# Decay exponents of an SSD block: four heads per matmul, with cumulative sums as moving rows read from a scratch

## The chip, the cores and the metric

The kernel runs on the 8 cores of one Trainium2 chip, each core on its own element of a batch of 8. The time is the device time of the slowest core, in microseconds (us); the median of the runs counts. PE is TensorE, DVE VectorE, ACT ScalarE, POOL GpSimd, and SP the engine that issues most transfers.

## What is computed

One layer of a backbone block: modulation, a projection, an SSD (a chunked linear scan in both directions) beside a Fourier mix, an output projection, and a gated feed-forward net. The change touches the SSD alone. Of the reference, for one direction:

```python
a_cs = jnp.cumsum(aq, axis=2)                         # within a chunk of 128 tokens
st = jnp.einsum('bcsgn,bcsgr,bcsgrp->bcgrpn', Bq, jnp.exp(a_end[:, :, None] - a_cs), xq)
h_fin, h_in = lax.scan(step, h0, ...)                 # state at the start of each chunk
seg = a_cs[:, :, :, None] - a_cs[:, :, None]
decay = jnp.exp(jnp.where(lower, seg, -jnp.inf))
scores = jnp.einsum('bcqgn,bcsgn->bcqsg', Cq, Bq)
y_diag = jnp.einsum('bcqsg,bcqsgr,bcsgrp->bcqgrp', scores, decay, xq)
y_off = jnp.einsum('bcqgn,bcgrpn,bcqgr->bcqgrp', Cq, h_in, jnp.exp(a_cs))
y = y_diag + y_off                                    # both directions are added, then
y = rms_norm((y + xs * d_skip) * silu(z), g_ssd)      # 12 heads of 64, 4 groups of 3 heads
```

There are 12 heads a direction, so 24 arrays of 128 x 128 exponents `seg` a chunk, masked to a triangle, and 16 chunks of output (2 chunks of context stand ahead of them).

## The kernel before

Every operation is recorded in program order with the tiles it reads and writes (`S.add`), and each engine runs its own list in that order; waits come from the tiles. So the order of the code is the order on each engine. A PSUM bank counts as written by whoever reads it: a bank is used by one after the other. `barrier` makes all engines wait for everything, transfers included.

The stages are: constants (POOL builds masks and, in `Sel`, a selection of heads; then it issues the loads of w_ada), modulation, input projection, convolution, the Fourier mix, preparation of the SSD (cumulative sums; `acsT_hl` and `uT_hl` hold the cumulative sums and the logarithm of the step minus them, transposed, in 48 rows: 24 heads as the high part and 24 as the low part of a bf16 pair), transposes of x, the backward pass over the states (L823 to L834), the loop over the 16 output chunks (L957 to L966), the output projection and the feed-forward net.

In the loop a chunk has these parts. `head(cc)`: the state copied to bf16 (ACT, L887), four score matmuls into bank SC (L889), the exponents of head groups 0 and 1, the products with the incoming states of both directions (L898), their scaling on DVE (L902), and the sum of both on POOL (L910). `tail2a(cc - 1)`: transposes of the gate into bank TR (L938), the product with it on DVE (L940), then on ACT a square, a logarithm, an exponential and a scaling (L941 to L947). `body(cc)`: for each of the four groups the multiply of decay and scores on DVE (L868) and nine output matmuls (L875, L878), with, between them, the exponents of groups 2 and 3, the transposes of B into bank TR (`st_a`, L791) with their copy on ACT (L635) and a product on DVE (L794), the transposes of the scaled output (`tail2b`, L953) with their copy on ACT (L635), and the update of the state (`st_b`: matmuls L803, POOL L808, two adds L812). At its end DVE adds the output banks (L927, L929).

The exponents of one group and direction are a mask matmul of 384 columns (L844) and, for each of three heads, one matmul that adds the cumulative sums (L848: `Sel` stationary, the sums moving) and one that adds the other term (L851: `uT_hl` stationary, `Sel` moving), each of 48 rows and 128 columns. Forward goes to bank EF, backward to bank EB; ACT takes the exponential of 384 columns (L859).

## Time and profile before

| | us |
|---|---|
| median of 3 runs (1709.37 to 1729.29) | 1711.22 |
| span of the profiled execution, slowest core | 1706.7 |
| busy PE / DVE / ACT / POOL | 1287.7 / 545.1 / 434.9 / 185.6 |
| share of the chain that ended last: PE / DVE / DMA / ACT | 64% / 11% / 11% / 5% |
| of it L848, L844, L851 (exponents) | 3%, 3%, 2% |

The busy times are sums over stages with different limits. The strips of the page cut the span into 40 slices of 42.7 us; PEclk there is the clock that TensorE was granted, in tenths of 2.4 GHz. A busy PE includes pipeline ends, so a row's duration is longer than the distance between two starts.

### The profile page before, as it was taken

The page shows a single profiled execution, that of the slowest core. Times are in us where ns is not written, and L with a number is a line of the kernel's source. Part 1 is how long each engine was busy: PE and PEld are TensorE (multiplying, and loading weights), DVE is VectorE, ACT ScalarE, POOL GpSimd, SP SyncE. Part 2 cuts the span into 40 slices and gives each one's busy share as a digit, 9 for nine tenths or more (in the row PEclk, how much of TensorE's full clock was granted, in tenths as well). Part 3 has the DMA queues.
Part 4 walks back from the last instruction along what each step waited for, and adds up shares of the span by engine and source line. Part 5 has one row for each costly group of instructions (what it writes and reads, how often), then busy time and mean ns, then how long its engine had stood idle before and what let it go on. Part 6 is the DMA issues. An engine that isn't in the chain of part 4 may idle for free.

```text
span 1706.7 us, 22543 instructions; the slowest of 8 cores (1684.7 to 1706.7 us)
## 1 busy us (share of the span) xinstructions
PE 1287.7 (75%) x6850; PEld 678.5 (40%) x6930; DVE 545.1 (32%) x921; ACT 434.9 (25%) x850; POOL 185.6 (11%) x188
## 2 busy tenths in 40 slices
PE   2470499999977763677777772774999995999993
PEld 1150344444422552455555551332444432444431
DVE  1020622333310048544444441663212014112014
ACT  0004322222220134244443441563111012111012
POOL 4100011000000000222221220000111110111110
PEclk9655599999999875555555555896999998999997
DMA  8938732222127300000000003224556347557343
GB/s 139 153 56 222 239 31 26 20 20 20 8 78 212 112 1 1 1 1 1 1 1 1 1 2 74 86 75 62 74 75 90 47 63 160 75 75 91 46 64 109
DMA packets 119874, 111.48 MB, mean 65 GB/s; under 512 B 32456, under 2 KB 101320, under 8 KB 119754
## 3 DMA queue, kind: packets, MB, share of 16 engines
q0 software_dynamic: 95168, 55.11, 25.8%
q1 hardware_dynamic: 24588, 54.93, 10.3%
q8 instruction: 58, 0.95, 0.2%
q14 instruction: 60, 0.49, 0.1%
HBM read 156.73 MB, written 8.39 MB: 97 GB/s over the span
## 4 chain that ended last, share of the span: by engine, by line
PE 64%; DVE 11%; DMA 11%; issue 6%; ACT 5%; POOL 1%; DVEq 1%; SPq 0%; ACTq 0%; POOLq 0%
PE ps L564 10%; PE ps L1097 9%; PE ps L1102 9%; PE ps L1119 9%; PE ps L602 5%; DMA arena<-w_ada 5%; PE ps L848 3%; PE ps L844 3%; DMA arena<-dfts 2%; PE ps L851 2%; PE ps L997 2%; DVE arena L868 2%; DVE arena L812 2%; DMA arena<-x 2%; PE ps L875 1%
## 5 line engine op out<-in xcount | busy, mean ns | idle before, releaser
L1097 PE MATMUL ps<-arena 128*128 128x512 bf16 x690 | 168.3, 385 | 27.9 <-ACT arena L1106 13.3
L564 PE MATMUL ps<-arena 128*128 128x512 bf16 (+3 forms) x832 | 182.7, 366 | 1.8 <-ACT arena L580 0.4
L1102 PE MATMUL ps<-arena 128*128 128x512 bf16 x690 | 165.9, 381 | 4.4 <-DVE arena L1137 3.6
L1119 PE MATMUL ps<-arena 128*128 128x512 bf16 x690 | 159.5, 387 | 6.7 <-DVE arena L1130 5.3
L1107 DVE TENSOR_TENSOR arena<-arena,ps 128x512 bf16<-128x512 bf16 x88 | 60.4, 687 | 253.6 <-PE ps L1102 235.5
L564 PEld LDWEIGHTS ps<-arena 128*128 128x128 bf16 (+1 forms) x856 | 83.5, 98 | 91.6 <-issue 4.6
L1106 ACT ACTIVATE arena<-ps 128x512 bf16<-128x512 f32 x88 | 52.4, 597 | 242.4 <-PE ps L1097 239.2
L1097 PEld LDWEIGHTS ps<-arena 128*128 128x128 bf16 x704 | 69.2, 99 | 112.7 <-issue 31.9
L1119 PEld LDWEIGHTS ps<-arena 128*128 128x128 bf16 x704 | 69.5, 99 | 96.3 <-issue 18.0
L1102 PEld LDWEIGHTS ps<-arena 128*128 128x128 bf16 x704 | 69.1, 98 | 88.5 <-issue 6.9
L875 PE MATMUL ps<-arena 128*128 128x64 bf16 x384 | 43.7, 237 | 72.2 <-DVE arena L868 72.2
L602 PE MATMUL ps<-arena 128*128 128x512 bf16 x392 | 94.9, 380 | 0.0
L851 PE MATMUL ps<-arena 48*128 48x128 bf16 x384 | 94.4, 311 | 0.0
L859 ACT ACTIVATE arena<-ps 128x384 bf16<-128x384 f32 x128 | 62.6, 490 | 116.1 <-PE ps L851 97.5
L848 PE MATMUL ps<-arena 48*128 48x128 bf16 x384 | 91.1, 302 | 0.0
L635 ACT ACTIVATE arena<-ps 128x512 bf16<-128x512 bf16 (+3 forms) x75 | 50.8, 679 | 140.6 <-PE ps L676 72.6
L997 PE MATMUL ps<-arena 128*128 128x512 bf16 x248 | 66.0, 423 | 24.5 <-DVE arena L988 23.6
L868 DVE TENSOR_TENSOR arena<-arena,ps 128x384 bf16<-128x384 bf16 x128 | 70.5, 551 | 24.8 <-ACT arena L859 10.0
L383 PE MATMUL ps<-arena 128*2 128x512 bf16 x96 | 37.7, 563 | 50.8 <-DMA arena<-w_ada 50.8
L606 ACT ACTIVATE arena<-ps,arena 128x512 bf16<-128x512 f32 x56 | 38.5, 687 | 135.2 <-PE ps L602 135.2
L598 DVE CAST arena<-ps 128x512 bf16<-128x512 f32 x56 | 38.8, 694 | 106.2 <-PE ps L564 70.1
L875 PEld LDWEIGHTS ps<-arena 128*128 128x128 bf16 x384 | 32.6, 127 | 88.1 <-issue 88.1
(170 smaller groups left out, 1686.2 us busy)
## 6 DMA issues: line engine op xcount, KB each, us to landing
arena<-x SPq DMA_DIRECT2D x48, 512.0 KB, 4.8
arena<-w_ada POOLq DMA_DIRECT2D x12, 1024.0 KB, 29.6
arena<-w_gate POOLq DMA_DIRECT2D x22, 512.0 KB, 5.8
arena<-w_up POOLq DMA_DIRECT2D x22, 512.0 KB, 7.7
arena<-w_down POOLq DMA_DIRECT2D x44, 256.0 KB, 4.3
arena<-dftc SPq DMA_DIRECT2D x32, 256.0 KB, 4.2
arena<-dfts SPq DMA_DIRECT2D x32, 256.0 KB, 4.5
out<-arena SPq DMA_DIRECT2D x16, 512.0 KB, 2.7
```

Source lines behind the costliest of these rows:

```text
L564: S.add('pe', lambda e, k=k, pa=pa, sl=sl, wc=wc, ntok=ntok, rhs_of=rhs_of: e.matmul(PB(pa)[0:wc, 0:ntok], lhsT=wst[sl][:, k, 0:wc], rhs=r ...
L602: S.add('pe', lambda e, k=k, pbb=pbb, dsl=dsl, pl=pl: e.matmul(PB(pbb).rearrange("p (r w) -> p r w", r=8), lhsT=dg[dsl][:, k, :], rhs=pl[: ...
L848: S.add('pe', lambda e, bank=bank, hh=hh, hd=hd, cc=cc: e.matmul(PB(bank)[:, hh * 128:(hh + 1) * 128], lhsT=Sel[0:48, hd, :], rhs=acsT_hl[ ...
L851: S.add('pe', lambda e, bank=bank, hh=hh, hd=hd, cc=cc: e.matmul(PB(bank)[:, hh * 128:(hh + 1) * 128], lhsT=uT_hl[0:48, cc * 128:(cc + 1) ...
L859: S.add('act', lambda e, bank=bank, d=d, esl=esl: e.activation(out=E_s[d][esl].rearrange("p a b -> p (a b)"), in_=PB(bank)[:, 0:384], func ...
L868: S.add('dve', lambda e, esl=esl, g=g, d=d: e.tensor_tensor(out=Wd[d][esl], in0=E_s[d][esl], in1=bc_mid(PB(SC)[:, g * 128:(g + 1) * 128], ...
L875: S.add('pe', lambda e, esl=esl, hh=hh, h=h, yb=yb, yc=yc, cc=cc, d=d: e.matmul(PB(yb)[:, yc:yc + 64], lhsT=Wd[d][esl][:, hh, :], rhs=x_to ...
L997: S.add('pe', lambda e, nh=nh, k=k, lt=lt, ob=ob: e.matmul(PB(ob[nh]), lhsT=lt, rhs=wout[:, k, nh * 512:(nh + 1) * 512], start=(k == 0), s ...
L1097: S.add('pe', lambda e, k=k, sl=sl, gb=gb, tok0=tok0, fi=fi: e.matmul(PB(gb), lhsT=wgs[sl][:, k, fi * 128:(fi + 1) * 128], rhs=h2T[:, k, t ...
L1102: S.add('pe', lambda e, k=k, sl=sl, ub=ub, tok0=tok0, fi=fi: e.matmul(PB(ub), lhsT=wus[sl][:, k, fi * 128:(fi + 1) * 128], rhs=h2T[:, k, t ...
L1107: S.add('dve', lambda e, tg=tg, ub=ub, fc=fc: e.tensor_tensor(out=hT[:, fc, tg * 512:(tg + 1) * 512], in0=sg[tg], in1=PB(ub), op=ALU.mult) ...
L1119: S.add('pe', lambda e, fc=fc, sl=sl, t=t, fi=fi: e.matmul(PB(t), lhsT=hT[:, fc, t * 128:(t + 1) * 128], rhs=wds[sl][:, fi, :], start=(fc ...
```

## The change

The exponents are made in blocks of four heads of one direction, three blocks a direction. A block is a mask matmul of 512 columns (L854) and one matmul (L856) of 50 rows and 512 columns. Its stationary side is `uT_hl` of the chunk with two more rows of ones. Its moving side is a tile `R`: in rows 0 to 47 the old selection of heads, in rows 48 and 49 the high and the low cumulative sums of this chunk, all heads side by side. These two rows come by a transfer on SP from a scratch in DRAM, to which all sums are stored once ahead of the x transposes (L739). There are two `R`; a chunk's rows are asked in the head of the chunk before (`ld_rows`). The blocks alternate between the banks EF and EB, each followed by an exponential of 512 columns (L859). All forward blocks stand in `head` ahead of the first L898, all backward blocks between the two. The multiply takes all 12 heads of a direction at once (L863, 1,536 elements), forward in `head`, backward at the start of `body`.

In `body` the B transposes then stand ahead of the output matmuls, and the state update ahead of the last six heads. `Sel` is gone from the constants; two masks are a third wider; POOL builds `R` in the SSD preparation. To make room, `hB` shares t1's place, `junky` yn's, and some tiles lie elsewhere.

```diff
-        def E_mm(cc, g):
...
-                    S.add('pe', lambda e, bank=bank, hh=hh, hd=hd, cc=cc: e.matmul(
-                        PB(bank)[:, hh * 128:(hh + 1) * 128], lhsT=Sel[0:48, hd, :], rhs=acsT_hl[0:48, cc * 128:(cc + 1) * 128],
-                        start=False, stop=False), reads=[], writes=[('ps', bank)])
-                    S.add('pe', lambda e, bank=bank, hh=hh, hd=hd, cc=cc: e.matmul(
-                        PB(bank)[:, hh * 128:(hh + 1) * 128], lhsT=uT_hl[0:48, cc * 128:(cc + 1) * 128], rhs=Sel[0:48, hd, :],
-                        start=False, stop=(hh == 2)), reads=[], writes=[('ps', bank)])
...
+        S.add('pool', lambda e: e.memset(uT_hl, 1.0), writes=['hlUT'])
...
+        S.add('sp', lambda e: e.dma_start(out=rows_d, in_=acsT_hl[0:48, :]), reads=['hlAT'], writes=['rows_d'], dma='rows_d')
+        for r in range(2):
+            S.add('pool', lambda e, r=r: e.memset(R[r], 0.0), writes=[('R', r)])
+            for c0 in (0, -24):
+                S.add('pool', lambda e, r=r, c0=c0: e.affine_select(out=R[r], in_=R[r], compare_op=ALU.not_equal, fill=1.0,
+                                                                    base=c0, pattern=[[-1, 24], [0, 128]], channel_multiplier=1),
...
+        def ld_rows(cc):
+            r = cc % 2
+            S.add('sp', lambda e, r=r, cc=cc: e.dma_start(
+                out=R[r][48:50, :, :], in_=rows_d.rearrange("(a h) t -> a h t", a=2)[:, :, cc * 128:(cc + 1) * 128]),
+                  reads=['rows_d'], writes=[('R', r)], dma=('R', r))
+
+        def E_block(cc, d, b):
+            bank = (EF, EB)[(3 * d + b) % 2]
+            r = cc % 2
+            mk = maskF4 if d == 0 else maskB4
+            h0 = 12 * d + 4 * b
+            S.add('pe', lambda e: e.matmul(PB(bank), lhsT=ident, rhs=mk.rearrange("p a b -> p (a b)"), start=True, stop=False),
+                  reads=[], writes=[('ps', bank)])
+            S.add('pe', lambda e: e.matmul(PB(bank), lhsT=uT_hl[0:50, cc * 128:(cc + 1) * 128],
+                                           rhs=R[r][0:50, h0:h0 + 4, :].rearrange("p a b -> p (a b)"), start=False, stop=True),
+                  reads=[('R', r)], writes=[('ps', bank)])
+            S.add('act', lambda e: e.activation(out=E_s[d][:, 4 * b:4 * b + 4, :].rearrange("p a b -> p (a b)"), in_=PB(bank), func=AF.Exp),
+                  reads=[('ps', bank)], writes=[('E_s', d, b)])
+
+        def W_mul(d):
+            S.add('dve', lambda e: e.tensor_tensor(
+                out=Wd[d].rearrange("p (g r) q -> p g r q", g=4), in0=E_s[d].rearrange("p (g r) q -> p g r q", g=4),
+                in1=PB(SC).rearrange("p (g o q) -> p g o q", g=4, o=1).to_broadcast([128, 4, 3, 128]), op=ALU.mult),
...
+            for b in range(3):
+                E_block(cc, 0, b)
+            if cc + 1 < NCH:
+                ld_rows(cc + 1)
...
                 if d == 0:
-                    E_mm(cc, 1)
-                    E_exp(1)
+                    W_mul(0)
+                    for b in range(3):
+                        E_block(cc, 1, b)
...
+            W_mul(1)
+            slot_f = st_a(cc, 0)
             W_y(cc, 0)
-            E_mm(cc, 2)
-            E_exp(2)
-            slot_f = st_a(cc, 0)
             W_y(cc, 1)
             if mid_hook is not None:
                 mid_hook()
-            E_mm(cc, 3)
-            E_exp(3)
+            st_b(cc, 0, hF, 'hF', slot_f)
             W_y(cc, 2)
-            st_b(cc, 0, hF, 'hF', slot_f)
             W_y(cc, 3)
```

How the rows of each engine stand now. First PE at the start of a chunk, in `head`; ps1 is SC, ps2 and ps3 are EF and EB, ps6 the first bank of the state products. Before (L848 and L851 stand three times in a row each time):

```order
L889 MATMUL ps1<-arena 128x128 x4
L844 MATMUL ps2<-arena 128x384
L848 MATMUL ps2<-arena 128x128
L851 MATMUL ps2<-arena 128x128
L844 MATMUL ps3<-arena 128x384
L848 MATMUL ps3<-arena 128x128
L851 MATMUL ps3<-arena 128x128
L898 MATMUL ps6<-arena 128x192 x2
```

Now, at the same place:

```order
L887 MATMUL ps1<-arena 128x128 x4
L854 MATMUL ps2<-arena 128x512
L856 MATMUL ps2<-arena 128x512
L854 MATMUL ps3<-arena 128x512
L856 MATMUL ps3<-arena 128x512
L898 MATMUL ps6<-arena 128x192 x2
```

Three blocks of two matmuls stand where two groups of seven stood (the third goes to ps2 again, like the first); three more stand behind this L898, and none in `body`.

Second, DVE from the adds of the output banks of one chunk to those of the next. Before:

```order
L927 TENSOR_TENSOR arena<-ps,arena 128x512
L929 TENSOR_TENSOR arena<-ps,arena 128x256
L902 TENSOR_TENSOR arena<-ps,arena 128x384 x4
L940 TENSOR_TENSOR arena<-arena,ps 128x768
L868 TENSOR_TENSOR arena<-arena,ps 128x384 x2
L794 TENSOR_TENSOR arena<-arena 128x768
L868 TENSOR_TENSOR arena<-arena,ps 128x384 x4
L812 TENSOR_TENSOR arena<-ps,arena 128x384 x2
```

Now (L925 and L927 are the adds, L938 the gate's product, L797 the old L794, L815 the old L812):

```order
L925 TENSOR_TENSOR arena<-ps,arena 128x512
L927 TENSOR_TENSOR arena<-ps,arena 128x256
L902 TENSOR_TENSOR arena<-ps,arena 128x384 x2
L863 TENSOR_TENSOR arena<-arena,ps 128x1536
L902 TENSOR_TENSOR arena<-ps,arena 128x384 x2
L938 TENSOR_TENSOR arena<-arena,ps 128x768
L863 TENSOR_TENSOR arena<-arena,ps 128x1536
L797 TENSOR_TENSOR arena<-arena 128x768
L815 TENSOR_TENSOR arena<-ps,arena 128x384 x2
```

One multiply has moved between the two pairs of L902, the other follows the gate's product, and none stands behind the state adds any more (before, two more L868 followed L812 ahead of the next L927).

Third, ACT over the same stretch. Before:

```order
L887 ACTIVATE arena<-arena 128x768
L859 ACTIVATE arena<-ps 128x384 x4
L941 ACTIVATE arena<-arena 128x768
L943 ACTIVATE arena<-arena 128x1
L945 ACTIVATE arena<-arena 128x1
L947 ACTIVATE arena<-arena 128x768
L859 ACTIVATE arena<-ps 128x384 x2
L635 ACTIVATE arena<-ps 128x512
L635 ACTIVATE arena<-ps 128x768
```

Now (L630 is the copy that was L635):

```order
L885 ACTIVATE arena<-arena 128x768
L859 ACTIVATE arena<-ps 128x512 x6
L939 ACTIVATE arena<-arena 128x768
L941 ACTIVATE arena<-arena 128x1
L943 ACTIVATE arena<-arena 128x1
L945 ACTIVATE arena<-arena 128x768
L630 ACTIVATE arena<-ps 128x512
L630 ACTIVATE arena<-ps 128x768
```

All six exponentials stand ahead of the square; the copy of the B transposes (128x512) directly follows the scaling.

## Rows read from the trace of the kernel before

**Rows 1.** The page's strip of granted TensorE clock, 40 slices of 42.7 us, in tenths

```profile
PEclk9655599999999875555555555896999998999997
```

**Rows 2.** One line on DVE, once a chunk: durations in ns, first and last start

```profile
L927 DVE TENSOR_TENSOR arena<-ps,arena x16: 681/682/683, 715.9 to 1032.6; 128x512 f32<-128x512 f32 x16
```

**Rows 3.** Busy us by engine (instructions), PEclk, DMA share, GB/s, one chunk's stretch

```profile
861.00:882.00 21.00, 16.16 (x126) 10.63 (x125) 10.25 (x18) 8.54 (x16) 4.04 (x2) 0.50 0.01 2
```

**Rows 4.** Waits between 696 and 1040 us: who for whom, us in total, times, longest

```profile
PE ps L875 <- DVE arena L868: 72.2, 64, 2.3
```

**Rows 5.** Timeline of one exponent group: start, duration in us, engine, line [idle before]

```profile
844.68 0.50 PE L844 MATMUL ps<-arena 128*128 128x384 bf16 x1
...
845.11 0.10 PEld L848 LDWEIGHTS ps<-arena 48*128 48x128 bf16 x1 [0.33 <-issue]
...
845.62 0.31 PE L851 MATMUL ps<-arena 48*128 48x128 bf16 x1
...
845.86 0.82 PE L898 MATMUL ps<-arena 128*128 128x192 bf16 x4
846.03 0.49 ACT L859 ACTIVATE arena<-ps 128x384 bf16<-128x384 f32 x1 [0.70 <-PE ps L851]
```

**Rows 6.** Costliest groups: line, engine, shapes, count | busy us, mean ns | idle before

```profile
L1106 ACT ACTIVATE arena<-ps 128x512 bf16<-128x512 f32 x88 | 52.4, 597 | 242.4 <-PE ps L1097 239.2
...
L868 DVE TENSOR_TENSOR arena<-arena,ps 128x384 bf16<-128x384 bf16 x128 | 70.5, 551 | 24.8 <-ACT arena L859 10.0
```

**Rows 7.** Timeline from the second state products to the transposes of the scaled output

```profile
848.88 0.82 PE L898 MATMUL ps<-arena 128*128 128x192 bf16 x4
...
849.49 0.56 DVE L902 TENSOR_TENSOR arena<-ps,arena 128x384 f32<-128x384 f32 x1 [1.73 <-PE ps L898]
...
850.22 0.56 DVE L902 TENSOR_TENSOR arena<-ps,arena 128x384 f32<-128x384 f32 x1 [0.17 <-DVE arena L902]
850.69 0.94 DVE L940 TENSOR_TENSOR arena<-arena,ps 128x768 f32<-128x768 f32 x1
...
851.73 0.84 ACT L941 ACTIVATE arena<-arena 128x768 bf16<-128x768 f32 x1 [2.20 <-DVE arena L940]
...
852.69 2.27 POOL L808 TENSOR_TENSOR arena<-arena 128x768 f32<-128x768 f32 x1
...
853.44 0.94 ACT L947 ACTIVATE arena<-arena 128x768 bf16<-128x768 f32 x1
...
856.38 0.60 ACT L635 ACTIVATE arena<-ps 128x512 bf16<-128x512 bf16 x1
...
857.13 0.80 PE L953 MATMUL ps<-arena 128*128 128x128 bf16 x6 [0.36 <-ACT arena L635]
```

**Rows 8.** Timeline of POOL at the program's start and ahead of the loop's stage

```profile
5.81 2.66 POOL L315 MEMSET arena<- 128x3072 bf16 x1
...
11.77 2.92 POOL L318 TENSOR_SCALAR_AFFINE_SELECT arena<-arena 128x3072 bf16<-128x3072 bf16 x1 [0.19 <-POOL arena L316]
...
16.10 4.56 POOL L379 DMA_DIRECT2D arena<-w_ada  x5 [0.26 <-issue]
...
632.19 0.74 POOL L782 MEMSET arena<- 128x768 f32 x1 [186.91 <-SPq L100]
```

**Rows 9.** Busy us at the start, columns as in Rows 3 (DMA share is second last)

```profile
14.00:16.00 2.00, 2.00 (x11) 2.00 (x11) 1.57 (x4) 0.00 (x0) 1.58 (x5) 1.00 0.98 285
...
17.00:18.00 1.00, 0.30 (x2) 0.21 (x2) 0.79 (x3) 0.00 (x0) 1.00 (x2) 1.00 0.31 80
```

**Rows 10.** Busy us ahead of the loop's stage, columns as in Rows 3

```profile
614.00:616.00 2.00, 2.00 (x22) 1.90 (x20) 1.07 (x2) 0.51 (x1) 0.00 (x0) 0.50 0.00 0
616.00:618.00 2.00, 1.78 (x27) 1.50 (x25) 0.88 (x2) 0.80 (x2) 0.00 (x0) 0.94 0.00 0
```

**Rows 11.** DMA issues: tile, queue, count, KB each, us to landing

```profile
arena<-g_post_ffn SPq DMA_DIRECT2D x1, 512.0 KB, 10.0
```

More of the change, by code:

```diff
@@ L693, in build_nc @@
         eaend = MD.alloc([NCH, 24], F32)
-        acsT_hl = MD.alloc([NCH * 128], BF16)
         uT_hl = MD.alloc([NCH * 128], BF16)
+        R = [MD.alloc([24, 128], BF16) for _ in range(2)]
         mark_f = MD.top
@@ L855, in E_exp @@
-        def E_exp(g):
-            esl = g % 2
-            for d in range(2):
-                bank = EF if d == 0 else EB
-                S.add('act', lambda e, bank=bank, d=d, esl=esl: e.activation(
-                    out=E_s[d][esl].rearrange("p a b -> p (a b)"), in_=PB(bank)[:, 0:384], func=AF.Exp),
-                      reads=[('ps', bank)], writes=[('E_s', d, esl)])
-        Wd = [Wt, Es]
-        def W_y(cc, g):
-            esl = g % 2
-            for d in range(2):
-                S.add('dve', lambda e, esl=esl, g=g, d=d: e.tensor_tensor(
-                    out=Wd[d][esl], in0=E_s[d][esl], in1=bc_mid(PB(SC)[:, g * 128:(g + 1) * 128], 3), op=ALU.mult),
-                      reads=[('E_s', d, esl), ('ps', SC)], writes=[('Wd', d, esl)])
+        def ld_rows(cc):
[3 more added lines that the diff above has]
+                  reads=['rows_d'], writes=[('R', r)], dma=('R', r))
@@ L874, in W_y @@
                 for d in range(2):
[L875 to L877 removed]
+                    S.add('pe', lambda e, h=h, yb=yb, yc=yc, cc=cc, d=d: e.matmul(
+                        PB(yb)[:, yc:yc + 64], lhsT=Wd[d][:, h, :], rhs=x_tok[:, cc, h * 64:(h + 1) * 64],
+                        start=(d == 0), stop=False), reads=[('Wd', d)], writes=[('ps', yb)])
                 S.add('pe', lambda e, h=h, yb=yb, yc=yc, cc=cc: e.matmul(
```

62 lines of the change are left out of this document (24 added, 38 removed).

## The prediction

> **What bounds the kernel now.** The strip of TensorE's clock on the page comes first [rows 1]. It is at a half (0.5, the 1.2 GHz level) from slice 16 to slice 25 of 40, some 640 to 1067 us, and at or near full speed in the long stages around them. Most of that stretch is the loop over 16 chunks of the SSD output, and the change is there. Next the view of one line that runs once a chunk: the 16 L927 start between 715.9 and 1032.6 us, so a chunk takes 316.7 / 15 = 21.1 us [rows 2]. The busy time of one such stretch follows [rows 3]: PE 16.2 of 21 us at granted clock 0.50, DVE 10.3, ACT 8.5, POOL 4.0, DMA almost nothing. So PE is first, and it is not always busy. The waits of the loop say what ends its idle time: 72.2 us, nearly all of it, go to L875 waiting for the multiply L868 on DVE [rows 4], 4.5 us a chunk. Of the 21.1 us then about 16.6 are matmuls that stream one after another, and a matmul less in that stream is time less.
>
> What the stream costs is read from the timeline [rows 5]. One exponent group (mask L844, then L848 and L851 three times) runs from 844.68 to 845.86 us: 1.18 us. Five starts of 128 columns lie between 845.11 and 845.62, 0.10 us each: 0.83 ns a column, the 1.2 GHz level. The mask's 384 columns are 0.32, but its successor starts 0.43 after it: 0.11 us are lost, with the weight load before it idle on "issue". After the last L851 0.24 go by, 0.13 more than its columns. So each change between 128 and 48 rows costs 0.11 to 0.13 us. A chunk has 8 such groups: 9.4 us.
>
> **The change, part by part.** *Exponents on PE.* 56 matmuls (9,216 columns) become 12 (6,144): six blocks of a mask of 512 columns and one matmul of 50 rows and 512 columns. A block is 2 x 0.427 plus the two changes of row count, 0.24: 1.10 us rounded up; six are 6.6 instead of 9.4. No row shows a 50-row matmul of 512 columns; the bounds are a block without pauses, 0.85, and the old group's 1.18. I take 1.10, since the neighbours (128 and 48 rows) are of this very kind.
>
> The Trainium skill (TensorE: Matmul & The Clock Gate, Part 2) says that a weight load is pulled ahead of running matmuls when the row groups don't conflict or it goes to the background buffer. By that rule the block is 0.85 us and the total 24 us lower; the idle 0.33 us before L848's load [rows 5] speaks against it here.
>
> *The chunk, walked through.* DVE and ACT work moves too, so I follow one chunk from the first score matmul (time 0), all on rows. PE: scores 0.43, three blocks to 3.73, L898 (4 x 192 columns, 0.64) to 4.37, three blocks to 7.67, second L898 from there. A block writes a bank that was read two blocks ago: exp starts 0.30 us after its matmul's columns end [rows 5] and takes 0.60 at 512 columns [rows 6], so the bank is free 0.15 us before it is wanted, with nothing lost. From the second L898 the old latencies hold [rows 7]: L902 0.61 later (8.28), its second half 0.73 on (9.01), L940 0.47 on (9.48), the square on ACT 1.04 on (10.52), the scaling L947 1.71 on (12.23), 0.94 long (13.17). Behind it on ACT stands the copy of the B transposes, 0.60 (13.84); 0.15 after that the six transposes L953 may use the bank (13.99). They take 0.64, the state matmuls 0.64, the last 18 output matmuls 0.96: 16.23. The next chunk's scores follow at once. Single steps differ between chunks by a tenth or two; I take 16.35.
>
> The rest has to fit beside this. The multiply of 1,536 elements: 0.55 us for 384 [rows 6], 0.68 for 512 [rows 2], 0.94 for 768 [rows 7], so about 1.0 ns an element and 1.75 us. The first one runs on DVE from 5.7 (after the first L902 pair) to 7.45, and L902 wants DVE at 8.28: 0.8 us to spare. The second runs behind L940, 10.4 to 12.1; the first 18 output matmuls then take 12.25 to 13.2, again 0.8 us before 13.99. Bounds: nothing gained below 1.75, since it is off the path; above, the slowest rate of any elementwise row, POOL's 2.27 us for 768 [rows 7], that is 4.5 us, which makes the chunk 20.2. DVE's own rows all read 1.0 ns, so I take 1.75. POOL: L808, behind L910, starts 2.47 us after the second L902 [rows 7], at 11.5, and ends at 13.8; the state adds want it at 15.2. Past these 1.4 us a later POOL is a later chunk.
>
> PE thus still waits 3.7 us a chunk, in three places: 8.95 to 10.6 (B transposes, for L940's bank), 11.0 to 12.25 (multiply), 13.2 to 14.0 (copy behind the scaling on ACT). The stall L868 -> L875 behind the state adds goes; the one behind L940 stays.
>
> Gain: 21.1 - 16.35 = 4.75 us a chunk, 16 chunks: **76 us**.
>
> *Rows from the scratch.* A load of 12 KB waits on SP only for the last block of the chunk two before its own, which ends at 7.7 of that chunk, and is wanted at 0.9 of its own, some 25 us later. Nothing else stands on SP's queue there, and the DMA engines are idle [rows 3]. The longest landing of a load on SP's queue, 10.0 us for 512 KB [rows 11], would be hidden. It costs nothing; without that cover each us beyond 25 is a us per chunk. The store of the rows (221 KB) is issued as soon as the copies of their transposes end, ahead of the 108 transposes of x and their copies, and only the barrier behind these waits for it. I count it at nothing; if it landed after them, the barrier would be later by the difference, once.
>
> *POOL.* Two memsets and four selects of 3,072 elements move from the program's start (one memset, two selects, from 5.81 to 14.69 us, 8.9 us there [rows 8]) to the stage before the loop, about 20 us with the new memset; POOL stood idle for 187 us before 632 us [rows 8]. Nothing is lost. At the start w_ada's loads, which POOL issues behind them, go out at about 7.8 instead of 16.1 us (the wider masks take some tenths). Yet the DMA engines are busy with other loads in that time, 0.98 at 14 to 16 us, and free only at its end, 0.31 at 17 to 18 [rows 9]. What w_ada's loads take earlier the others get later. So not 8.3 us are gained but the free share, about **2 us** (bounds 0 and 8.3).
>
> The shared buffers (hB in t1, junky in yn) add waits on work that ended many us before: nothing.
>
> Sum: 78 us of the profiled span 1706.7, so 1628.7. That execution lies 4.5 us under the median of 1711.2 us; on the median's scale **1633 us**, 4.6% faster.
>
> **The rivals.** *The clock rises.* In the stage before, PE runs transposes of 128 rows back to back (22 in two us) and the clock goes from 0.50 to 0.94 within 614 to 618 us [rows 10]. The new head of a chunk has 8.9 us of matmuls without a wait, half of the exponent columns with 128 rows. For it speaks that; against it that PE streams from 844.68 to past 848.88 us in the old loop [rows 5, 7], as it does in every chunk, and the loop reads 0.50 throughout [rows 1, 3]. If the whole loop ran at 2.4 GHz, a block would be limited by its bank's turn, 0.86 us: the head ends some 2.4 us sooner and the tail's matmuls save 1.1, 3.5 us a chunk, 56 us: 1577. If it holds in half the loop, 1605.
>
> The Trainium skill (TensorE: Matmul & The Clock Gate, Part 1) says that the throttled clock is the default and sustained matmul activity releases it; by that the loop would go this way, the trace agrees at 614 to 618 us and disagrees in the old loop.
>
> *The multiply becomes the bound, with less gain.* Were one multiply d us, the chunk is 11.2 + 2d once d passes 2.6. At POOL's rate (4.5) the gain is 0.9 us a chunk: 1695. *The same on the other side:* from d = 4.95 nothing is left, and at d = 6.0 (3.9 ns an element) the chunk is 2.1 us longer than now: 1743. The 128 L868 at 0.55 us [rows 6], which read the same bank with the same repeated operand, speak against both.
>
> *The change does little, since PE's time isn't the end.* This needs the waits to grow by what the matmuls lose. The walk leaves 3.7 us of PE waits against 4.5 before, so the loss would have to sit in an operation that I have no row for, and that is again the multiply; it is counted there.
>
> **How the numbers follow.** Forecast 0.72, with 1609 to 1650 as its own range (a block of 0.85 or 1.18: 24 us less or 8 more; the start at 0 or 8.3; some us of noise). The clock 0.13 (1577 to 1605). A slower multiply 0.12, half of it between 1650 and 1677 and half within 2%. Slower 0.03. The range 1600 to 1660 leaves out most of the clock's case and the multiply's above 1660: 0.10 and 0.10. 2% is 34 us, about what a measurement of this kernel can tell from no change: faster 0.72 + 0.13 + 0.06 = 0.91, same 0.06, slower 0.03.
>
> **What would show it.** A chunk (the line that adds the first output bank) 16.2 to 16.5 us apart; the new block 1.1 us from mask to mask at clock 0.50; the 1,536-element multiply at 1.75 us; PE's longest waits those for L938 and for the multiply behind it; no wait for the row loads; w_ada's first load asked at about 8 us, and the end of its phase only 2 us earlier. Wrong would be a granted clock above 0.5 in the loop, a block near 0.85, or a multiply over 2.6 us.

## The result, and the profile after

The change makes the kernel faster by 6.6%: the ratio of its runs to those of the kernel before is 0.9335, with a 95% interval of 0.9294 to 0.9377. The medians are 1604.06 us now and 1712.98 us for the kernel before beside it. (Medians here take in executions in which one die ran at a lower clock; the ratios, and the times given for b_moving and a_mask32, leave them out.) On the time of 1711.22 the ratio is 1597 us. The forecast was 1633 and its range began at 1600: the direction was right and the loop is where the time went, the size was too small, and the result lies just under the range.

| | before | after |
|---|---|---|
| span of the profiled execution, slowest core | 1706.7 us | 1592.8 us |
| busy PE / DVE / ACT / POOL | 1287.7 / 545.1 / 434.9 / 185.6 | 1192.3 / 540.0 / 427.1 / 184.5 |
| a chunk of the loop | 21.1 us | 13.74 us |
| the same, as the prediction walked it | | 16.35 us |

The strip of the clock on the page of after, and the line that adds the first output bank, once a chunk (columns: duration in ns, least, median and most; first and last start), answer to [rows 1, 2]:

```profile
PEclk9555579999999977557777759969999998999996
L925 DVE TENSOR_TENSOR arena<-ps,arena x16: 679/681/681, 712.4 to 918.5; 128x512 f32<-128x512 f32 x16
```

A chunk is 206.1 / 15 = 13.74 us, 2.6 us shorter than the walk. The strip tells why: slices 19 to 23, which lie within the loop, read 7 where the loop read 5. The views by windows answer to [rows 3], first two stretches of the first chunk, then a mean of the loop, then two microseconds at a time over one later chunk (columns: busy time of PE, PEld, DVE, ACT and POOL, then the granted clock, DMA share, GB/s):

```profile
702.00:704.00 2.00, 2.00 (x5) 0.35 (x4) 1.83 (x3) 0.60 (x1) 0.00 (x0) 0.50 0.00 0
704.00:706.00 2.00, 2.00 (x11) 1.09 (x11) 1.07 (x2) 1.19 (x2) 0.00 (x0) 0.50 0.00 0
760.00:820.00 60.00, 39.58 (x344) 25.40 (x342) 45.61 (x54) 34.74 (x62) 16.19 (x10) 0.74 0.01 2
...
780.00:782.00 2.00, 2.00 (x28) 1.96 (x27) 1.08 (x3) 0.81 (x1) 0.00 (x0) 0.50 0.03 8
782.00:784.00 2.00, 1.80 (x10) 0.58 (x7) 1.06 (x3) 1.83 (x3) 0.00 (x0) 0.98 0.00 0
...
786.00:788.00 2.00, 1.47 (x12) 0.86 (x12) 2.00 (x3) 1.22 (x3) 0.00 (x0) 1.00 0.00 0
788.00:790.00 2.00, 0.11 (x2) 0.14 (x3) 1.83 (x4) 0.10 (x1) 0.97 (x1) 0.73 0.03 6
790.00:792.00 2.00, 0.98 (x14) 0.79 (x13) 2.00 (x2) 1.72 (x5) 2.00 (x2) 0.50 0.00 0
```

In the first chunk the clock is 0.50, on this core and on the seven others. From the second chunk's head on it is at 1.00 (the 2.4 GHz level) in the head of each chunk, 782 to 788 us here, and back at 0.50 by 790 us (14 or 15 rises in 16 chunks on each of the eight cores). What PE did before each turn is read from its timeline (columns: start, duration, engine, line, operation, shape; in brackets idle time and who ended it):

```profile
702.88 0.61 PE L854 MATMUL ps<-arena 128*128 128x512 bf16 x1
703.42 0.61 PE L856 MATMUL ps<-arena 50*128 50x512 bf16 x1
703.96 0.61 PE L854 MATMUL ps<-arena 128*128 128x512 bf16 x1
...
779.52 0.80 PE L951 MATMUL ps<-arena 128*128 128x128 bf16 x6 [0.55 <-ACT arena L630]
780.11 0.85 PE L806 MATMUL ps<-arena 128*128 128x192 bf16 x4
...
781.73 0.56 PE L887 MATMUL ps<-arena 128*128 128x128 bf16 x4
782.13 0.38 PE L854 MATMUL ps<-arena 128*128 128x512 bf16 x1
...
782.76 0.39 PE L854 MATMUL ps<-arena 128*128 128x512 bf16 x1
...
786.79 0.50 PE L898 MATMUL ps<-arena 128*128 128x192 bf16 x4
...
789.89 0.59 PE L794 MATMUL ps<-arena 128*128 128x128 bf16 x4 [2.26 <-DVE arena L938]
...
795.38 0.56 PE L887 MATMUL ps<-arena 128*128 128x128 bf16 x4
```

A block is 703.96 - 702.88 = 1.08 us at 0.50 and 782.76 - 782.13 = 0.63 at 1.00. Before the rise PE had worked through output matmuls, transposes, state matmuls, output matmuls and scores, all over 128 rows, with one pause of 0.55. Before the fall it waited for the gate's product: the wait is 2.26 us long and the fall lies within it (0.73 in the window from 788 to 790 us). The waits of the loop (700 to 940 us; total, times, longest) answer to [rows 4]:

```profile
PE ps L794 <- DVE arena L938: 34.4, 15, 2.6
...
PE ps L873 <- DVE arena L863: 18.0, 16, 2.4
...
PE ps L951 <- ACT arena L630: 8.2, 15, 0.6
...
PE ps L854 <- ACT arena L859: 6.8, 29, 1.0
```

PE waits about 4 us a chunk, in the three places of the walk: for L938's bank, for the multiply, and for the copy behind the scaling. A fourth, small one is new: 0.2 us twice a chunk for an exponential, as the blocks of the faster head overtake ACT. No wait names the row loads. The multiply stands on the page's list of costliest groups:

```profile
L863 DVE TENSOR_TENSOR arena<-arena,ps 128x1536 bf16<-128x1536 bf16 x32 | 55.9, 1746 | 0.0
```

### The profile page after: what moved, and what is told of

Its sections match the earlier page's. It is cut to its first block, busy times and chain, and to the rows that moved or that the text cites. A ratio compares the mean times of both kernels' runs of the same rounds, so it can differ in the third digit from the quotient of the medians.

```text
span 1592.8 us, 20799 instructions; the slowest of 8 cores (1571.4 to 1592.8 us)
## 1 busy us (share of the span) xinstructions
PE 1192.3 (75%) x6226; PEld 603.0 (38%) x6226; DVE 540.0 (34%) x825; ACT 427.1 (27%) x818; POOL 184.5 (12%) x192
## 4 chain that ended last, share of the span: by engine, by line
PE 60%; DVE 12%; DMA 12%; ACT 7%; issue 7%; POOL 1%; DVEq 1%; SPq 0%; ACTq 0%; POOLq 0%
PE ps L559 11%; PE ps L1096 10%; PE ps L1101 9%; PE ps L1118 9%; PE ps L597 5%; DMA arena<-w_ada 5%; DVE arena L863 3%; DMA arena<-dfts 3%; PE ps L996 2%; DMA arena<-x 2%; DVE arena L815 2%; ACT arena L630 1%; DMA arena<-w_out 1%; DVE arena L902 1%; PE ps L407 1%
## 5 line engine op out<-in xcount | busy, mean ns | idle before, releaser
L559 PE MATMUL ps<-arena 128*128 128x512 bf16 (+2 forms) x856 | 185.6, 366 | 0.4 <-ACT arena L575 0.4
L1105 ACT ACTIVATE arena<-ps 128x512 bf16<-128x512 f32 x88 | 52.4, 597 | 243.0 <-PE ps L1096 239.9
L1096 PEld LDWEIGHTS ps<-arena 128*128 128x128 bf16 x704 | 69.2, 99 | 112.2 <-issue 31.5
L1118 PEld LDWEIGHTS ps<-arena 128*128 128x128 bf16 x704 | 69.5, 99 | 96.6 <-issue 18.2
L1101 PEld LDWEIGHTS ps<-arena 128*128 128x128 bf16 x704 | 69.2, 98 | 88.7 <-issue 7.3
L630 ACT ACTIVATE arena<-ps 128x512 bf16<-128x512 bf16 (+3 forms) x75 | 50.6, 675 | 138.3 <-PE ps L671 70.8
L378 PE MATMUL ps<-arena 128*2 128x512 bf16 x96 | 41.4, 608 | 44.0 <-DMA arena<-w_ada 44.0
L482 PE MATMUL ps<-arena 128*128 128x128 bf16 x144 | 18.1, 306 | 65.6 <-DVE arena L476 65.4
L1086 POOL DMA_DIRECT2D arena<-w_gate x22 | 19.3, 876 | 377.2 <-PE ps L1101 242.8
L859 ACT ACTIVATE arena<-ps 128x512 bf16<-128x512 f32 x96 | 57.0, 596 | 19.8 <-PE ps L856 18.4
L1124 ACT ACTIVATE arena<-ps 128x512 bf16<-128x512 f32 x32 | 18.8, 589 | 154.3 <-PE ps L1118 152.4
L806 PE MATMUL ps<-arena 128*128 128x192 bf16 x144 | 29.0, 354 | 40.9 <-ACT arena L835 30.7
L863 DVE TENSOR_TENSOR arena<-arena,ps 128x1536 bf16<-128x1536 bf16 x32 | 55.9, 1746 | 0.0
```

The lines of the kernel that those rows point to most:

```text
L378: S.add('pe', lambda e, k=k, sl=sl, pb=pb: e.matmul(PB(pb)[0:2, :], lhsT=scT[:, k, :], rhs=wa[sl][:, k, :], start=(k == 0), stop=(k == 7)) ...
L559: S.add('pe', lambda e, k=k, pa=pa, sl=sl, wc=wc, ntok=ntok, rhs_of=rhs_of: e.matmul(PB(pa)[0:wc, 0:ntok], lhsT=wst[sl][:, k, 0:wc], rhs=r ...
L630: S.add('act', lambda e: e.activation(out=out_ap, in_=in_ap, func=AF.Identity), reads=rkeys, writes=wkeys)
L859: S.add('act', lambda e: e.activation(out=E_s[d][:, 4 * b:4 * b + 4, :].rearrange("p a b -> p (a b)"), in_=PB(bank), func=AF.Exp), reads=[ ...
L863: S.add('dve', lambda e: e.tensor_tensor(out=Wd[d].rearrange("p (g r) q -> p g r q", g=4), in0=E_s[d].rearrange("p (g r) q -> p g r q", g= ...
L1096: S.add('pe', lambda e, k=k, sl=sl, gb=gb, tok0=tok0, fi=fi: e.matmul(PB(gb), lhsT=wgs[sl][:, k, fi * 128:(fi + 1) * 128], rhs=h2T[:, k, t ...
```

## The experiments

The prediction's losing rival, that the clock rises, is what happened. So the question is what raises it. Three causes were put up. A: matmuls over all 128 rows raise it, and those over 48 do not. B: the longer matmuls of the blocks raise it. C: the new order of the work raises it, whatever rows its matmuls have. The first four kernels change one thing each.

**Rows alone (b_rows128).** The kernel before, in its old order and with all its old matmuls, whose 48-row operands are read over 128 rows. Rows 48 to 127 are zeros, so the sums are the same.

```diff
-   lhsT=Sel[0:48, hd, :], rhs=acsT_hl[0:48, cc * 128:(cc + 1) * 128]
+   lhsT=Sel[:, hd, :], rhs=acsT_hl[:, cc * 128:(cc + 1) * 128]
-   lhsT=uT_hl[0:48, cc * 128:(cc + 1) * 128], rhs=Sel[0:48, hd, :]
+   lhsT=uT_hl[:, cc * 128:(cc + 1) * 128], rhs=Sel[:, hd, :]
```

> The kernel before, with the exponent matmuls L848 and L851 given 128 rows (80 of them zeros) instead of 48: same columns, same order, same waits, same result. Theory A (rows: the clock rises when matmuls that use all 128 rows stream nearly without pause): the granted clock leaves 0.50 in the loop, chunk 16 to 18 us, total 1630 to 1660. Theory B (the clock rose because of 512-column matmuls) and theory C (it rose because the changed chunk has longer stretches without a wait): clock stays 0.50; only the pauses at changes of row count go (8 groups x 0.22 us), chunk 19.3 us, total about 1683.

Measured: 1622.99 us, ratio 0.9502 [0.9469, 0.9535]. The line once a chunk, a window of the loop, and the starts of one exponent group at the lower clock:

```profile
L929 DVE TENSOR_TENSOR arena<-ps,arena x16: 681/683/685, 714.4 to 948.6; 128x512 f32<-128x512 f32 x16
760.00:820.00 60.00, 36.97 (x514) 30.48 (x512) 41.04 (x72) 32.79 (x65) 16.15 (x8) 0.94 0.01 2
801.24 0.51 PE L846 MATMUL ps<-arena 128*128 128x384 bf16 x1
...
802.18 0.52 PE L846 MATMUL ps<-arena 128*128 128x384 bf16 x1
```

A chunk is 234.2 / 15 = 15.6 us, and the granted clock is 0.94 in this window, and 0.87 from the first L929 to the last, where it was 0.50. No matmul is gone, none is longer, nothing is in another place: of the three only A forecast a rise, and its 16 to 18 us a chunk and 1630 to 1660 us were still too cautious. The group also went from 1.18 us [rows 5] to 802.18 - 801.24 = 0.94, with no pause where the row count used to change. Eight groups make that 1.9 us of the 5.5 gained a chunk; the rest goes with the clock. So pauses went together with rows here; a_mask32 below parts the two.

**Moving rows alone (b_moving).** The blocks' second matmul (50 rows, moving cumulative sums), but for groups of three heads and in the old order; exponentials of 384 and multiplies of 384 as before.

```diff
-   (mask of 384, then per head two matmuls of 48 rows and 128 columns)
+   PB(bank)[:, 0:384], lhsT=uT_hl[0:50, cc * 128:(cc + 1) * 128],
+   rhs=R[r][0:50, h0:h0 + 3, :], start=False, stop=True
```

> The moving rows alone: the old order and the old groups of three heads and 384 columns, but one 50-row matmul of 384 columns in place of six of 128. A group is 0.32 + 0.32 + 0.24 = 0.88 us instead of 1.18, 2.4 us less a chunk. Theories A and C (rows, or length without waits): the order is the old one and less PE work stands between the waits, so the clock stays at 0.50, chunk 18.7 us, total about 1673. Theory B (wide matmuls): the clock rises, chunk under 17.5, total under 1655.

Measured: 1660.91 and 1661.82 us, beside 1704.72 to 1710.44 for the kernel before: 0.973.

```profile
L932 DVE TENSOR_TENSOR arena<-ps,arena x16: 682/684/685, 707.6 to 984.0; 128x512 f32<-128x512 f32 x16
707.60:984.00 276.40, 202.76 (x1260) 105.33 (x1260) 153.81 (x271) 124.83 (x239) 60.55 (x30) 0.52 0.01 2
...
732.00:734.00 2.00, 0.66 (x7) 0.47 (x5) 1.83 (x4) 0.00 (x0) 0.68 (x1) 0.89 0.00 0
```

18.4 us a chunk, at 0.50 but for four rises of some 3 us in the 16 chunks (one of them at 732 us; three to six rises on each of the eight cores). A and C had forecast none, so this is a small miss of both. But the clock does not rise in every chunk, and the chunk is far from B's 17.5 us: fewer and longer matmuls save their own time and bring little clock. B falls as the cause of what the changed kernel does.

**The new order alone (a_order).** The changed kernel's order, blocks of four heads, exponentials of 512 and multiplies of 1,536, but the exponents made with the old pairs of 48-row, 128-column matmuls.

```diff
-   matmul(PB(bank), lhsT=uT_hl[0:50, ...], rhs=R[r][0:50, h0:h0 + 4, :], start=False, stop=True)
+   for hh in range(4):
+       matmul(..., lhsT=Sel[0:48, hd, :], rhs=acsT_hl[0:48, ...], start=False, stop=False)
+       matmul(..., lhsT=uT_hl[0:48, ...], rhs=Sel[0:48, hd, :], start=False, stop=(hh == 3))
```

> The new order, blocks of four heads, exponentials of 512 and products of 1536, but the old 48-row matmuls of 128 columns (eight behind each mask) with the old selection tile, and no row loads. At 0.50 a block is 1.52 us instead of 1.08 and a chunk 18.9 us, total about 1676: theory B, which has no wide second matmul here. Theories A and C: the clock rises at the end of a chunk as in the changed kernel, a block at full speed is 0.9 us, chunk 14.9 to 15.3 us, total about 1615.

Measured: 1627.69 us, ratio 0.9534 [0.9511, 0.9558]; 15.9 us a chunk in place of the 14.9 to 15.3 that A and C gave, and the clock at 0.73 in the window in which the kernel before reads 0.50 (0.68 from the first L928 to the last):

```profile
L928 DVE TENSOR_TENSOR arena<-ps,arena x16: 678/680/681, 713.7 to 952.3; 128x512 f32<-128x512 f32 x16
760.00:820.00 60.00, 46.26 (x479) 33.12 (x476) 40.36 (x48) 31.19 (x55) 12.95 (x8) 0.73 0.00 1
```

The order alone raises the clock, with the old matmuls, though not in every chunk: it rises ten or eleven times in 16 chunks on each core. That does not decide against A, since the order takes the exponents out of the tail and so puts the tail's 128-row work together. It speaks for A and C alike, and against B once more.

**All rows in the blocks too (a_rows128).** The changed kernel with 128 rows in place of 50 in each block's second matmul (the rest zeros).

```diff
-   lhsT=uT_hl[0:50, cc * 128:(cc + 1) * 128], rhs=R[r][0:50, h0:h0 + 4, :]
+   lhsT=uT_hl[:, cc * 128:(cc + 1) * 128], rhs=R[r][:, h0:h0 + 4, :]
```

> The changed kernel with the second matmul of a block given 128 rows (78 of them zeros) instead of 50: same result. Theory A: the clock rises no later than now, or earlier, and the pauses of 0.24 us a block go; where exponentials don't limit, the head is shorter: chunk 13.0 to 13.5 us instead of 13.74, total 1585 to 1597. Theories B and C: the clock as now, only the pauses go: chunk 13.3 to 13.7.

Measured: 1591.95 us, ratio 0.9330 [0.9287, 0.9373], a chunk of 13.6 us, the clock at 0.75: as the changed kernel. The head already ran at 1.00 there, and what follows it, the waits of the tail, is the same. So the time does not part the theories. The first chunk does (first a window of the loop; then, of core 3, the scores of the first chunk and two windows behind them):

```profile
760.00:820.00 60.00, 40.24 (x363) 27.41 (x361) 42.94 (x53) 35.26 (x61) 12.95 (x8) 0.75 0.01 2
684.72 0.63 PE L887 MATMUL ps<-arena 128*128 128x128 bf16 x4
686.00:688.00 2.00, 1.06 (x3) 0.15 (x1) 0.66 (x2) 1.07 (x2) 0.00 (x0) 0.73 0.00 0
688.00:690.00 2.00, 1.52 (x9) 0.78 (x10) 0.56 (x2) 1.49 (x4) 0.00 (x0) 1.00 0.00 0
```

In the changed kernel the head of the first chunk stays at 0.50 on all eight cores; no core rises within 14 us of its first scores. Here, in the same order and with the same matmuls but for their rows, all eight rise within 2 to 9 us of them. And PE is not the busier for it: it waits 1.34 us in that head for an exponential, in the changed kernel 1.01. That is what A says; neither the order (C) nor the length of the matmuls (B) differs.

The next two kernels part A from C. Both add four matmuls of 512 columns to the chunk's tail, in the same four places, into an idle bank that nobody reads. They differ in the rows, and in the stationary tile that these rows need.

**The tail's 128-row work broken by 48-row matmuls (a_break).**

```diff
+       def thin(n):
+           for j in range(n):
+               S.add('pe', lambda e: e.matmul(PB(EB), lhsT=uT_hl[0:48, 0:128], rhs=maskF4[0:48, :, :]..., start=True, stop=True), ...)
             W_y(cc, 1)
+            thin(1)
             if mid_hook is not None:
                 mid_hook()
+            thin(1)
             st_b(cc, 0, hF, 'hF', slot_f)
+            thin(1)
             W_y(cc, 2)
+            thin(1)
             W_y(cc, 3)
```

> The changed kernel with four matmuls more in each chunk, of 48 rows and 512 columns into an idle PSUM bank, put between the 128-row products of the chunk's tail (after the second, ahead of the state products, ahead of the third and of the fourth group of products); their output is read by nobody. In the changed kernel the granted clock rises from 0.50 to 1.00 where the tail's 128-row matmuls end and the head begins (782 us in its trace). Theory A1, an unbroken run of 128-row matmuls is what raises it: then the clock stays at 0.50 in the head, or rises only within it, and a chunk is 16.4 us (my walk at half clock) to 18 us (with four times 0.43 us more), the profiled run 1634 to 1660 us. Theory A2, what counts is how much of the work uses all the rows, and four thin matmuls among some 60 change little: the clock rises where it does now and a chunk is 13.7 us plus four times 0.21 to 0.43 us, 14.6 to 15.4 us, the profiled run 1607 to 1620 us.

**The same four with 128 rows (a_full4).**

```diff
-   matmul(PB(EB), lhsT=uT_hl[0:48, 0:128], rhs=maskF4[0:48, :, :]...)
+   matmul(PB(EB), lhsT=ident, rhs=maskF4...)
```

> The counterpart of the kernel with four thin matmuls in the tail: the same four, in the same places, into the same idle bank, of the same 512 columns, but over all 128 rows. Beside the changed kernel it adds the same time; beside the kernel with thin ones it differs in the rows alone. Theory A, the rows in use decide: the clock rises in each chunk again, as in the changed kernel or earlier, and a chunk is 13.7 us plus four times 0.21 to 0.43 us, at most 15.5, at least 13.3 (if the clock stays up longer), the profiled run 1585 to 1620 us. Rival, the four took the rise away by being there (the PE was busier, the tail longer, the wait at its end shorter): the clock stays at 0.50 through the loop, a chunk is 17.9 us as with the thin ones, the profiled run about 1655 us.

Measured: a_break 1656.91 us, a_full4 1601.06 (one execution each, the profiled one; on the eight cores a chunk is 17.9 us in the first and 14.4 to 14.5 in the second). For each the line once a chunk and a window of the loop, a_break first:

```profile
L934 DVE TENSOR_TENSOR arena<-ps,arena x16: 692/692/692, 712.6 to 981.1; 128x512 f32<-128x512 f32 x16
760.00:820.00 60.00, 51.54 (x297) 24.08 (x295) 35.22 (x41) 27.78 (x49) 11.94 (x8) 0.50 0.01 1
```

```profile
L934 DVE TENSOR_TENSOR arena<-ps,arena x16: 678/681/682, 708.8 to 926.1; 128x512 f32<-128x512 f32 x16
760.00:820.00 60.00, 41.93 (x346) 23.92 (x347) 42.90 (x51) 33.67 (x61) 15.22 (x10) 0.83 0.01 2
```

With thin matmuls the clock stays at 0.50 through the whole loop and a chunk is 268.5 / 15 = 17.9 us; with full ones it is 0.83 and 14.5 us. The order is the same, so C falls. PE was busier with the thin ones (51.5 of 60 us against 41.9) and got the lower clock. In part it was busier because that clock made its work longer; but if busy time raised the clock, this would have raised it all the sooner. Within A the time is the one that A1 gave; A2 took four thin matmuls for little, and they were not.

The Trainium skill (TensorE: Matmul & The Clock Gate, Part 1) says that the throttled clock is the default and that activity releases it, judged by how busy the engine has been. These two runs disagree with busy time as the measure.

**A mask of 32 rows (a_mask32).** Here the head's 128-row matmuls are thinned and the tail is left alone. The mask is left out of 96 of 128 steps, and each exponential is taken of zero times its input.

```diff
-   matmul(PB(bank), lhsT=ident, rhs=mk..., start=True, stop=False)
+   matmul(PB(bank), lhsT=ident[0:32, :], rhs=mk[0:32, :, :]..., start=True, stop=False)
-   activation(..., func=AF.Exp)
+   activation(..., func=AF.Exp, scale=0.0)
```

> The changed kernel with the mask's matmul cut from 128 rows to 32 (so the mask is left out of the other 96 steps, and each exponential is taken of zero times its input so that it stays finite: the weights of the scan are all one). No instruction is added, removed or made shorter by its columns. Theory A2, the rows in use over the work as a whole set the clock: the head now has no 128-row matmuls but 4 of scores and 8 of state products (192 columns), so it falls to 0.50 again soon after its start: the head takes 6.5 to 7.7 us in place of 5.2, a chunk 15 to 16.4 us, the profiled run 1613 to 1634 us. Theory A1, the run of 128-row matmuls in the tail raises the clock and it then holds until the engine stalls: nothing changes, a chunk is 13.5 to 14 us and the profiled run 1590 to 1600 us.

Measured: 1617.28 us for the profiled run. The line once a chunk, three windows and PE's rows in them:

```profile
L925 DVE TENSOR_TENSOR arena<-ps,arena x16: 680/681/681, 714.7 to 939.7; 128x512 f32<-128x512 f32 x16
806.00:808.00 2.00, 1.80 (x10) 0.68 (x9) 0.47 (x2) 1.67 (x4) 0.00 (x0) 1.00 0.00 0
808.00:810.00 2.00, 2.00 (x6) 0.42 (x5) 1.83 (x3) 1.05 (x3) 0.00 (x0) 0.63 0.00 0
810.00:812.00 2.00, 2.00 (x12) 1.27 (x11) 1.46 (x2) 1.00 (x2) 0.00 (x0) 0.50 0.01 4
808.58 0.60 PE L854 MATMUL ps<-arena 32*128 32x512 bf16 x1
809.11 0.60 PE L856 MATMUL ps<-arena 50*128 50x512 bf16 x1
809.65 0.60 PE L854 MATMUL ps<-arena 32*128 32x512 bf16 x1
```

15.0 us a chunk. Behind this tail the clock still rises, in eight or nine of the 16 chunks on each core, but it falls to 0.50 in the middle of the head, while PE works with no wait over 0.2 us. In the changed kernel it rises in nearly every chunk and holds to the end of the head. So the head's rows count as well as the tail's, and an unbroken run in the tail is not the whole of it: the chunk and the time are those of A2, though A2 had not foreseen that half of the chunks would have no rise. Both runs agree with rows counting over all of the work, with four thin matmuls weighing more in it than I thought. The run settles one more thing. A change of row count also costs a pause of 0.11 us, and pauses could have been the cause in place of rows. Yet here a block is 809.65 - 808.58 = 1.07 us at 0.50, the pauses as in the changed kernel (1.08): rows have gone, pauses have stayed, and the clock falls. The Trainium skill (TensorE: Matmul & The Clock Gate, Why this matters for your kernels) says that a single matmul of 32 rows takes the time of one of 128; the trace agrees at equal clock, 0.53 us from start to start (808.58 to 809.11) and 0.54 in the changed kernel (702.88 to 703.42).

**What the fall costs: fillers in the waits (a_fill, a_fill128).** Matmuls of 128 rows and 512 columns, read by nobody, where PE waits. Four of them are 1.03 us at 1.00. The second kernel has the 128-row blocks as well.

```diff
+            fill(9, EF)
             slot_f = st_a(cc, 0)
+            fill(4, EB)
             W_y(cc, 0)
             W_y(cc, 1)
+            fill(4, EF)
             if mid_hook is not None:
                 mid_hook()
```

> The changed kernel with 17 matmuls more in each chunk, of 128 rows and 512 columns into idle PSUM banks and read by nobody: nine ahead of the four transposes that wait for the second multiply, four behind them, four ahead of the third transposes of the tail, so that TensorE works where it now waits (2.4 us behind the multiply, 2.6 us and 2.3 us in the tail). In the changed kernel the granted clock falls to 0.50 in these waits. Theory A, work of full rows keeps the clock up: it stays near 1.00 from the second chunk to the end of the loop, the tail's own matmuls take half as long, and a chunk is 12.0 to 13.0 us against 13.74, the time 1565 to 1592 us. Rival, the clock falls on its own account after some microseconds at 1.00 whatever the engine does: then the fillers run at half clock (17 times 0.43 = 7.3 us, less the 6 to 7 us of waits), a chunk is 14 to 16 us, the time 1600 to 1640 us.

> The kernel with fillers in the stalls, and with the blocks' second matmul over all 128 rows too (the rows from 50 to 127 are zero), so that no matmul of the loop uses fewer than 128. Theory A: as with the fillers alone or a little better, a chunk of 12.0 to 12.8 us, the clock above 0.95 throughout the loop, the time 1565 to 1590 us. Rival, the clock falls by itself: 14 to 16 us, 1600 to 1640 us.

Measured: 1585.65 us, 0.9286 [0.9259, 0.9312], and 1581.06 us, 0.9260 [0.9234, 0.9287]. Of the second:

```profile
L933 DVE TENSOR_TENSOR arena<-ps,arena x16: 680/681/682, 711.2 to 905.5; 128x512 f32<-128x512 f32 x16
760.00:820.00 60.00, 47.26 (x444) 26.38 (x451) 45.89 (x56) 37.22 (x66) 12.96 (x8) 1.00 0.01 2
...
803.40 0.38 PE L854 MATMUL ps<-arena 128*128 128x512 bf16 x1 [1.19 <-ACT arena L859]
```

The clock is 1.00 throughout, so it does not fall by itself, and it falls in the changed kernel because of the waits. A chunk is 194.3 / 15 = 12.95 us (13.2 to 13.4 on the cores of the first, where the clock still falls once to three times), a little above what I expected. PE, at full speed, now waits 1.19 us for the first exponential, which stands on ACT behind the copy of the forward state; DVE is busy 45.9 of 60 us. That the chain through these two sets the length is a reading of the waits; the next kernels test the copy's part of it. Beside a_rows128, its own kernel without fillers (13.6 us), it gains 0.65 us a chunk. The ratios of the two just touch.

**That copy moved behind the first exponential (a_hf; with fillers a_fill_hf and, with 11 fillers in place of 17, a_fill_hf_few).**

```diff
-            S.add('act', lambda e: e.activation(out=hF_bf, in_=hF, func=AF.Identity), ...)
             for g in range(4):   # scores
...
+            E_block(cc, 0, 0)
+            S.add('act', lambda e: e.activation(out=hF_bf, in_=hF, func=AF.Identity), ...)
+            E_block(cc, 0, 1)
+            E_block(cc, 0, 2)
```

> The changed kernel with ScalarE's copy of the forward state (0.84 us, waits for the state's last addition) moved behind the first exponential of the chunk instead of ahead of it; nothing else. In the changed kernel the first exponential starts when that copy is done (782.92 us, 0.8 us behind the scores' block). If the exponentials set the head's length at full clock, the head starts up to 0.8 us sooner on ScalarE, the state products wait for the copy 0.6 us longer, and a chunk gains 0.2 to 0.6 us: 13.1 to 13.5 us, the time 1594 to 1602 us against 1604. If TensorE's own work sets it, nothing changes, 1600 to 1608 us.

> The kernel with fillers and blocks of 128 rows throughout, with ScalarE's copy of the forward state behind the first exponential. There the third block's first matmul waits 1.19 us for the first exponential, which waits for that copy; with the copy behind it the exponential starts 0.8 us sooner. The second multiply of the head then starts when VectorE's two state products are done, 0.5 to 0.9 us sooner. A chunk is 12.0 to 12.4 us against 12.92, the time 1567 to 1575 us against 1581. If the chain through VectorE (busy 16 us of 20) decides alone, it stays at 12.9 us and 1581.

> As the kernel with fillers, 128 rows and the moved copy, with 11 fillers a chunk instead of 17 (six, three and two). If what stands in the waits need only break the longest of them, the clock stays at 1.00 and the time is the same, 1565 to 1575 us; if the clock falls back to 0.50 in the waits that are left, as in the changed kernel, the chunk returns towards 13 to 13.5 us and the time to 1585 to 1600 us.

| | median us | ratio, interval | chunk us |
|---|---|---|---|
| changed kernel | 1604.06 | 0.9335 [0.9294, 0.9377] | 13.74 |
| a_hf | 1597.57 | 0.9367 [0.9329, 0.9406] | 14.35 |
| a_fill128 | 1581.06 | 0.9260 [0.9234, 0.9287] | 12.95 |
| a_fill_hf | 1574.41 | 0.9229 [0.9194, 0.9265] | 12.57 |
| a_fill_hf_few | 1585.32 | 0.9271 [0.9232, 0.9310] | 12.78 |

The ratios, not the medians, compare these kernels; the chunk is that of the profiled core. Alone, the moved copy gives nothing: the interval overlaps that of the changed kernel, and the chunk of 13.1 to 13.5 us that I expected did not come (14.35). It is longer than the changed kernel's as the clock misses more of its rises: 11 to 13 in 16 chunks on each core, in place of 14 or 15. With the clock held up it gives 0.38 us a chunk, less than the 0.5 to 0.9 that I expected. a_fill_hf is the fastest kernel of this study; against the changed kernel it is 1.1% faster, and the two intervals do not meet. With fewer fillers the clock falls again in some chunks: its mean over the loop is 0.91 to 0.98 on the eight cores and a chunk 12.7 to 13.3 us, 13.0 or more on six of them (the table has the slowest core's). That is nearer to the second of the two expectations, though the time lies between that of a_fill_hf and that of the changed kernel, not clearly apart from either.

## Why the prediction was wrong

**The walk was right, at the clock it assumed.** a_break runs the whole loop at 0.50, and its PE rows test the walk:

```profile
785.19 0.61 PE L887 MATMUL ps<-arena 128*128 128x128 bf16 x4
...
792.75 0.82 PE L898 MATMUL ps<-arena 128*128 128x192 bf16 x4
...
798.93 0.80 PE L960 MATMUL ps<-arena 128*128 128x128 bf16 x6
...
802.08 0.61 PE L915 MATMUL ps<-arena 48*128 48x512 bf16 x1
802.62 0.29 PE L873 MATMUL ps<-arena 128*128 128x64 bf16 x2
...
803.09 0.61 PE L887 MATMUL ps<-arena 128*128 128x128 bf16 x4
```

The second L898 starts 7.56 us after the scores (walk 7.67), and the transposes of the scaled output (L960) 13.74 after them (walk 13.99). The thin matmul ahead of L960 lies in the wait for the copy, which ends on ACT at 798.79, and costs nothing. From L960 to the next scores go 4.16 us, of which three thin matmuls, with the pauses ahead of and behind them, are about 0.65 each (L915 here: 0.54 to the next start, 0.12 ahead of it): some 2.2 are left (walk 2.24). Without the thin ones a chunk is then about 16.0 us (walk 16.23, taken as 16.35). One step of the walk does not add up, by 0.07: 13.17 and the copy's 0.60 make 13.77. A block took 1.08 (taken 1.10), the multiply 1.746 (taken 1.75), and from the second L898 to the next scores the changed kernel, whose clock is up at the start of that stretch, needs 795.38 - 786.79 = 8.59 us (walk 8.56). The waits stand where they were put, and the row loads cost nothing. So the change itself, at the old clock, is worth what was forecast or a little more: 21.1 - 16.0 = 5.1 us a chunk (forecast 4.75).

**The step that failed is the clock.** The rival of the rising clock was given 0.13 because "PE streams from 844.68 to past 848.88 us in the old loop [rows 5, 7], as it does in every chunk, and the loop reads 0.50 throughout [rows 1, 3]". The rows were read rightly, but that stream is not the new one. Of its 56 exponent matmuls a chunk 48 use 48 rows of the array, and they stood between all other work; b_rows128 shows that these rows, or the pauses beside them, were what kept it at 0.50, and a_mask32 that it was the rows. The row that spoke for the rise, 128-row transposes at 614 to 618 us [rows 10], was the closer relative of the new tail, and I put the stream ahead of it. In the changed kernel the head takes 786.79 - 781.73 = 5.06 us in place of 7.67. That is 2.6 us a chunk over 15 chunks, 39 us, and covers the 36 us between the forecast's span, 1628.7, and the measured one.

**The rival's own prices came out, in part by luck.** It gave 1605 for a clock that is up in half of the loop, by halving its 3.5 us a chunk: the loop's mean is 0.75, half of the time at each level, and the time is 1597. But the half that is up is the head, where 2.4 of the 3.5 us were; the head alone gained 2.6. For a whole loop at 2.4 GHz it took 3.5 us off the walk, 12.85 a chunk and 1577 us: a_fill128 has 12.95 and 1581, though with 17 matmuls more and no change of row count. The rival also had another place for the rise: the long stream of the new head, but in the first chunk that head stays at 0.50. The rise comes with the tail ahead of it. What the prediction lacked was its chance. With a chance nearer to a half the range would have had to reach under 1600.

**The start was sized too large.** w_ada's first load is asked at 7.7 us in all cores, as forecast (7.8). The last start of the matmuls that it feeds (L383 before, L378 now) lies at 103.7 to 106.1 us before, 104.82 in the mean of the eight cores, and now at 99.4 to 107.9, 104.15 in the mean: 0.7 us gained in place of 2, within the scatter of the cores. On the slowest cores it went from 105.1 to 105.4.

**What stays open.** The runs show that, with order and columns the same, the rows which a matmul uses decide whether the clock rises, that zeros in these rows count as well as values, and that work of full rows in the waits holds it up. They do not show how the chip weighs rows against time. Nor was it found why in some kernels the clock rises in some chunks and not in others of the same work (eight or nine of 16 in a_mask32, three to six in b_moving). a_break and a_full4 rest on one execution each, though their eight cores agree.

## What to carry to other kernels

When a change takes out or lumps together matmuls that use few rows of the array, the old stage's clock says nothing of the new one: cost the stage at both levels, and give both a real chance. A stage at 1.2 GHz whose matmuls use a part of the rows can be tried with the operands padded with zeros to 128 rows; here, with nothing else changed, that alone gave 5.0% of the kernel's time (the pauses that went with it included). Where a stage waits on other engines, matmuls that nobody reads can pay for themselves: here 17 of them took 0.65 us off a chunk.

## What the runs showed of the hardware that I had not expected

- More matmul work made the loop faster: 17 matmuls more in each chunk, read by nobody, took the chunk from 13.6 us (a_rows128) to 12.95 (a_fill128), as the granted clock went from 0.75 to 1.00 in the loop. The times are 1592 and 1581 us, and the intervals of their ratios just touch.
- A busier TensorE can have the lower clock: busy 51.5 of 60 us at 0.50 in a_break, 41.9 of 60 at 0.83 in a_full4. The rows of four matmuls a chunk, with their stationary tile and the pauses beside them, are the only difference between the two.
- The pause of 0.11 to 0.13 us ahead of a matmul [rows 5] goes away when it and its neighbour use the same rows: the old group takes 0.94 us in place of 1.18 with every row in use.
